# Trailing sums of the pooling branch: from PoolE to VectorE

## The diff under test

The additions, and the product that corrects the first 16 columns of the stream, leave PoolE's list and stand in VectorE's list at the mix that reads them. VectorE waits there for ScalarE's two copies, the halo and the mix before. Each addition waits for the one before through `sums`, now on VectorE alone. PoolE keeps the small copies of halo, history and pooling state, with a semaphore `tail_in` for the history.

```diff
# PoolE, at "pre"
-                    A, B = A_, B_
-                    e.tensor_tensor(out=A[:, :, 2:L], in0=Ui[:, :, 2:L], in1=Ui[:, :, 1:L - 1], op=ALU.add).then_inc(sums, 1)
-                    ns += 1
-                    if w >= 4:
-                        e.wait_ge(sums, ns)
-                        e.tensor_tensor(out=B[:, :, 4:L], in0=A[:, :, 4:L], in1=A[:, :, 2:L - 2], op=ALU.add).then_inc(sums, 1)
-                        ns += 1
...
# VectorE, at "mix"
-                    e.wait_ge(sums, sums_at[a])
+                    L = 432 if c < NCH - 1 else 464
+                    b0 = 2 * g
+                    Ui, A, B = U[:, it % 3, :, :], A_, B_
+                    e.wait_ge(*gone(("pu", it, g, 0, c)))
+                    e.wait_ge(*gone(("pu", it, g, 1, c)))
+                    e.wait_ge(halo, it + 1)
+                    if c == NCH - 1:
+                        e.wait_ge(tail_in, it // NCH + 1)
+
+                    if it:
+                        e.wait_ge(pu_mix, it)
+                    e.tensor_tensor(out=A[:, :, 2:L], in0=Ui[:, :, 2:L], in1=Ui[:, :, 1:L - 1], op=ALU.add).then_inc(sums, 1)
+                    ns += 1
+                    e.wait_ge(sums, ns)
+                    if w >= 4:
+                        e.tensor_tensor(out=B[:, :, 4:L], in0=A[:, :, 4:L], in1=A[:, :, 2:L - 2], op=ALU.add).then_inc(sums, 1)
+                        ns += 1
+                        e.wait_ge(sums, ns)
+                    if w >= 8:
+                        e.tensor_tensor(out=A[:, :, 8:L], in0=B[:, :, 8:L], in1=B[:, :, 4:L - 4], op=ALU.add).then_inc(sums, 1)
+                        ns += 1
+                        e.wait_ge(sums, ns)
+                    if w >= 16:
+                        e.tensor_tensor(out=B[:, :, 16:L], in0=A[:, :, 16:L], in1=A[:, :, 8:L - 8], op=ALU.add).then_inc(sums, 1)
+                        ns += 1
+                        e.wait_ge(sums, ns)
+                    if c == 0:
+                        e.tensor_tensor(out=F[:, :, 16:32], in0=F[:, :, 16:32], in1=invc[:, b0:b0 + 2, :], op=ALU.mult).then_inc(sums, 1)
+                        ns += 1
+                        e.wait_ge(sums, ns)
```

More of the change, by code:

```diff
@@ L334, in build_program @@
         sums = sem("sums")
+        tail_in = sem("tail_in")
         pu_mix = sem("pu_mix")
@@ L473, in _ @@
             e.dma_start(out=vst, in_=sv.rearrange("s t c -> t s c")).then_inc(st_in, 16)
-            ns = 0
             n_m = 0
@@ L488, in _ @@
                     it, g, c = a
-                    w, b0 = 2 << g, 2 * g
-                    L = 432 if c < NCH - 1 else 464
+                    b0 = 2 * g
                     Ui = U[:, it % 3, :, :]
@@ L494, in _ @@
                     if c == NCH - 1:
-                        e.tensor_copy(out=Ui[:, :, 400:464].rearrange("p j (s x) -> p j s x", s=2)[:, :, :, 0:16], in_=hist[:, b0:b0 + 2, :, :]).then_inc(sums, 1)
-                        ns += 1
+                        e.tensor_copy(out=Ui[:, :, 400:464].rearrange("p j (s x) -> p j s x", s=2)[:, :, :, 0:16], in_=hist[:, b0:b0 + 2, :, :]).then_inc(tail_in, 1)
                         e.tensor_copy(out=pout[:, b0:b0 + 2, 0, :], in_=Ui[:, :, 385:400]).then_inc(po_done, 1)
                         e.tensor_copy(out=pout[:, b0:b0 + 2, 1:3, :], in_=Ui[:, :, 400:464].rearrange("p j (s x) -> p j s x", s=2)[:, :, :, 17:32]).then_inc(po_done, 1)
-                        e.wait_ge(sums, ns)
                     if it < 19:
@@ L507, in _ @@
                             e.memset(U[:, (it + 1) % 3, :, 0:16], 0.0).then_inc(halo, 1)
-                    if it:
-                        e.wait_ge(pu_mix, it)
-                    e.wait_ge(halo, it + 1)
-                    A, B = A_, B_
-                    e.tensor_tensor(out=A[:, :, 2:L], in0=Ui[:, :, 2:L], in1=Ui[:, :, 1:L - 1], op=ALU.add).then_inc(sums, 1)
-                    ns += 1
-                    if w >= 4:
-                        e.wait_ge(sums, ns)
-                        e.tensor_tensor(out=B[:, :, 4:L], in0=A[:, :, 4:L], in1=A[:, :, 2:L - 2], op=ALU.add).then_inc(sums, 1)
[L518 to L531, removed]
                 elif kind == "br":
@@ L536, in _ @@
                     n_m += 1
[L539 to L543, removed]
         @block.scalar
@@ L661, in _ @@
         def _(e):
-            n_n = n_m = n_vo = 0
+            n_n = n_m = n_vo = ns = 0
             for kind, a, banks, blocks in steps:
@@ L701, in _ @@
                     e.wait_ge(e_exp, 4)
+                    e.wait_ge(cst, 16 * 4)
                     e.memset(E[0:64, 0, :, 64:128], 0.0).then_inc(e_done, 1)
```

## The computation

```python
def pool_branch(u, hist, start, pool_w, pool_scale):
    full = jnp.concatenate([hist.astype(u.dtype), u], axis=1).astype(jnp.float32)
    cs0 = jnp.pad(jnp.cumsum(full, axis=1), ((0, 0), (1, 0), (0, 0)))
    for g, w in enumerate(POOL_WINDOWS):          # windows 2, 4, 8, 16 on 4 channel groups
        ssum = cs0[..., POOL_HIST + 1:...] - cs0[..., POOL_HIST + 1 - w:...]
        means.append(ssum / cnt)                  # cnt = min(w, pos + 1)
    mixed = (jnp.concatenate(means, axis=-1) - u.astype(jnp.float32)).astype(u.dtype)
    mixed = jnp.einsum('bngc,gcd->bngd', mixed.reshape(B, N, N_POOL_GROUPS, POOL_GROUP), pool_w)
    return mixed.reshape(B, N, POOL_WIDTH) * pool_scale

a = (attn_o * silu(ag)) @ w_attn_br
p = (pool_o * silu(pg)) @ w_pool_br
y = x + (sigmoid(ma) * a + sigmoid(mp) * p) @ w_out
```

## Where the time went without the edit

| | before |
|---|---|
| median of 3 runs | 798.91 us (795.42 to 851.7) |
| the profiled execution | 794.01 us |
| its span on the slowest core | 792.5 us |
| TensorE busy in the span | 673.8 us (85%) |
| VectorE | 331.5 us (42%) |
| ScalarE | 336.1 us (42%) |
| PoolE | 181.5 us (23%) |

### Profiler output for the unedited kernel

One profiled execution on the slowest core, in us unless ns is written; L12 is line 12 of the kernel. 1 busy time (PEld: TensorE's weight loads), 2 busy tenths in 40 slices (PEclk: granted clock), 3 DMA queues, 4 the chain that ended last, 5 costly groups with the idle time before them and its releaser, 6 DMA issues.

```text
span 792.5 us, 12401 instructions; the slowest of 8 cores (787.4 to 792.5 us)
## 1 busy us (share of the span) xinstructions
PE 673.8 (85%) x3792; PEld 350.3 (44%) x3792; DVE 331.5 (42%) x509; ACT 336.1 (42%) x756; POOL 181.5 (23%) x213
## 2 busy tenths in 40 slices
PE   0288879999999966678866777699999999999998
PEld 0155545555555522223322322255555555555554
DVE  1145554410000059886898788612122222223333
ACT  3147776963333375566766677321111111110000
POOL 1200001000000036651255434222222322230100
PEclk9999999999999979788998899799999999999999
DMA  8963877212221200100100101293312320332334
GB/s 179 255 160 68 103 160 123 41 27 41 41 41 30 37 14 1 27 1 1 29 0 1 28 15 16 71 309 54 54 18 36 55 37 17 54 55 88 138 143 151
DMA packets 28927, 53.86 MB, mean 68 GB/s; under 512 B 2848, under 2 KB 15328, under 8 KB 28864
## 3 DMA queue, kind: packets, MB, share of 16 engines
q0 software_dynamic: 11936, 21.04, 17.0%
q1 hardware_dynamic: 16640, 30.33, 13.9%
q10 hardware_dynamic: 288, 1.70, 0.6%
HBM read 61.93 MB, written 12.64 MB: 94 GB/s over the span
## 4 chain that ended last, share of the span: by engine, by line
PE 62%; DVE 12%; ACT 11%; issue 10%; DMA 3%; SPq 1%; ACTq 0%; DVEq 0%
PE pb L791 56%; DVE arena L717 7%; DMA invc<-cINV 3%; ACT ga L577 3%; DVE gp L755 2%; ACT ga L579 2%; ACT arena L605 2%; PE pb L875 2%; DVE arena L727 1%; PE pb L880 1%; ACT arena L619 1%; PE pb L811 1%; ACT ga L553 1%; SPq L397 1%; PE pb L896 1%
## 5 line engine op out<-in xcount | busy, mean ns | idle before, releaser
L791 PE MATMUL pb<-hT,ring 128*128 128x416 bf16 x2000 | 386.5, 347 | 9.9 <-DVE gp L755 4.7
L791 PEld LDWEIGHTS pb<-hT,ring 128*128 128x128 bf16 x2000 | 195.2, 100 | 182.3 <-issue 40.5
L651 ACT ACTIVATE arena<-pb 128x416 bf16<-128x416 f32 x80 | 41.3, 517 | 212.7 <-PE pb L791 212.6
L764 DVE SCALAR_TENSOR_TENSOR arena<-arena,pb 128x416 f32<-128x416 bf16 x80 | 47.0, 587 | 176.8 <-PE pb L791 176.8
L458 POOL DMA_DIRECT2D ring<-wts x78 | 42.3, 545 | 284.2 <-PE pb L791 249.9
L717 DVE TENSOR_TENSOR arena<-arena 128x512 bf16<-128x512 bf16 (+2 forms) x140 | 100.6, 758 | 6.6 <-ACT arena L605 5.5
L605 ACT ACTIVATE arena<-pb 128x512 bf16<-128x512 f32 (+2 forms) x140 | 72.8, 552 | 53.4 <-DVE arena L717 52.0
L535 POOL TENSOR_TENSOR qm<-arena 128x416 bf16<-128x416 f32 x40 | 42.5, 1061 | 195.3 <-DVE arena L764 195.3
L791 PE MATMUL pb<-ga,ring 128*128 128x416 bf16 x320 | 62.8, 339 | 0.0
L791 PE MATMUL pb<-gp,ring 128*128 128x416 bf16 x320 | 62.8, 339 | 0.0
L857 PE MATMUL pb<-qm,arena 64*128 64x512 bf16 (+2 forms) x140 | 35.9, 391 | 24.9 <-ACT arena L605 24.7
(11 more groups left out here) (64 smaller groups left out, 555.4 us busy)
## 6 DMA issues: line engine op xcount, KB each, us to landing
ring<-wts POOLq DMA_DIRECT2D x78, 256.0 KB, 4.4
yT<-arena SPq DMA_DIRECT2D x40, 208.0 KB, 1.9
gp<-x SPq DMA_DIRECT2D x16, 512.0 KB, 16.6
arena<-xT SPq DMA_DIRECT2D x8, 832.0 KB, 13.9
scr<-ga SPq DMA_DIRECT2D x1, 3072.0 KB, 32.6
arena<-scr SPq DMA_DIRECT2D x4, 512.0 KB, 8.0
arena<-xT ACTq DMA_DIRECT2D x2, 832.0 KB, 6.8
ga<-ng POOLq DMA_DIRECT2D x1, 256.0 KB, 10.3
```

Source lines behind the costliest of these rows:

```text
L651: e.activation(out=th[:, n_m % 2, w, :], in_=pb[b][:, 0:CH], func=AF.Tanh, scale=0.5).then_inc(emptied[b], 1)
L764: e.scalar_tensor_tensor(out=tt[:, n_m % 2, w, :], in0=th[:, n_m % 2, w, :], scalar=1.0, in1=pb[b][:, 0:CH], op0=ALU.add, op1=ALU.mult).th ...
L791: ins = e.matmul(pb[b][:, 0:CH], lhsT=wb[:, kc, :], rhs=src[:, kc, cols(c)], start=(kc == 0), stop=(kc == 7))
```

## A guess before measuring

VectorE was taken to pace the attention and pooling stage: 57 us added against 44 to 55 us back, 2 to 13 us more, partly into idle time, 1 us counted on the end, giving 800 us, range 784 to 817 us.

## On the chip

Change in run time: +3.6%.

| | before | after |
|---|---|---|
| median | 797.44 us (5 runs) | 824.25 us (5 runs) |
| ratio | | 1.0357, 95% interval 1.0335 to 1.0379 |
| span, slowest core of the profiled run | 792.5 us | 821.5 us |
| VectorE busy in the span | 331.5 us | 332.0 us |
| last mix of the pooling branch starts at | 502.68 us | 529.10 us |

The kernel is 3.6% slower. Some runs of each kernel have one die slowed down as a whole; the ratios leave those out, and so does the 818.5 us given for the first experiment. Up to 285 us the traces agree (TensorE busy 228.97 and 227.67 us). Of the 29 us between the spans, 26.4 us have appeared by the last mix, so nearly the whole loss is in the attention and pooling stage, which now ends near 533 us.

What follows compares the result with a forecast made beforehand.

Steps and rivals of the forecast that it cites:

- The obstruction by PoolE: Attention and pooling stage: PoolE's additions slow VectorE's score multiplies (L717); removing them gives back 44 to 55 us.
- The cost of the additions: On VectorE in the attention and pooling stage: 50 float32 additions at 1.15 us each, 57 us added.
- the sum predicted for it: VectorE's balance in the attention and pooling stage, additions against removed obstruction: 2 to 13 us more.
- part of it goes into the 35 us that VectorE sits idle: Attention and pooling stage: part of VectorE's extra 2 to 13 us is absorbed by its 35 us of idle time.
- I count 1 us of it on the end: Kernel's end: 1 us counted, with bursts of 4.6 us in the first group delaying score multiplies ScalarE and TensorE await.
- The rival named in the prediction: Score chain: bursts land whole, obstruction partly hidden in waits; 57 us added, 35 saved, about 821 us; slower: chance 0.20.

Runs made afterwards that it cites:

- the first experiment: The changed kernel with the two gate products moved ahead of the additions and the mix in VectorE's list: 818.5 us, ratio 1.0302 to the kernel before.

## Afterwards

### Why the prediction was wrong

The forecast was no change, 800 us; 824.25 us were measured. The main cause is where the additions stand, not what they cost: in VectorE's list they form one row of up to four, joined by the mix (the mean minus the token) and the gate products (which empty the PSUM banks of the pooling matmul). While such a row runs, no score multiply of the attention (exponential times bias) can start: for 6.7 us from 320.25 us of its timeline, and nine times in the stage for over 6 us, against once before. With the same 50 additions on VectorE and none on PoolE, but one at a time between score steps, the kernel took 782.4 us.

- **The obstruction by PoolE: right, in kind and size.** It was put at 44 to 55 us of VectorE's time for the score multiplies; their busy time fell by 48.8 us, from 96.8 to 48.0 us. With the additions left out everywhere the kernel took 750.5 us, 5.5% less than before, so on PoolE they cost 44 us at the end of the kernel. That is near to the 49, but no run separates the obstruction in it from other effects of the additions.
- **The cost of the additions: right in size.** The estimate was 1.15 us each; in the row of four that begins at 320.25 us they start 1.15 to 1.16 us apart (1.05 us long). VectorE's busy time in the stage stayed at 185 to 186 us, and the sum predicted for it, plus 2 to plus 13 us with the waits between additions, held.
- **The step that failed: "part of it goes into the 35 us that VectorE sits idle", the bursts' delay against it, "I count 1 us of it on the end".** The prediction took a balance of VectorE's work for a balance of the kernel's time. Nothing went into idle time: VectorE's idle time in the stage grew from 35 to 63 us. Over the kernel without additions the changed kernel pays 72 us (1.0357 less 0.9451, of 795 us) for 57 us of additions.
- **The rival named in the prediction came near in its total, but not in its terms.** It had the bursts land whole on the score chain, 57 us added, and only 35 us saved because the obstruction was partly hidden: 22 us more, about 821 us. By the runs 72 us were added and 44 us saved. Its first half is the mechanism, priced too low; its second half did not happen.
- **Why a burst on PoolE was cheaper than the same burst on VectorE.** PoolE's additions held VectorE up as well, but a score multiply got through behind each. In VectorE's timeline before, while PoolE ran additions from 314.00, 315.75 and 317.50:

```profile
313.07 6.65 DVE L717 TENSOR_TENSOR arena<-arena 128x512 bf16<-128x512 bf16 x4
```

  Those are four score multiplies in 6.65 us; in the changed kernel there was none in 6.7 us. ScalarE, with three slots for its exponentials, then stands: 27 waits of up to 6.3 us after, 43 of up to 3.7 us before. The runs show that the place in the list, and not the amount of work, makes the loss.
- **The 72 us, taken apart by runs.** Spread singly without waits the additions cost 31 us (0.9845 less 0.9451). Waiting for each addition's end costs 9.5 us more (0.9964). Standing in one row, behind the gate products, costs 20 us more (1.0214). Standing ahead of mix and gate products costs the last 11 us (1.0357). The steps are differences of ratios, each uncertain by about 2 us.
- **What looked like the cause and was the smaller part.** TensorE's largest new wait was 39.7 us for the gate products, against 4.7 us before. With the gate products moved ahead of the additions and the mix that wait vanished and the kernel was still 3.0% slower than before (818.5 us); with mix and gate products both ahead it was 2.1% slower (811.4 us).
- **TensorE's granted clock** was lower where TensorE stood idle longer: 0.80 with 77 us idle in the stage of the profiled core, 0.86 before with 59 us, 0.87 with the additions spread and 51 us, 0.95 without them and 32 us. The busy time for the same matmuls was 170.9, 161.5, 159.1 and 145.7 us. Against the kernel before it explains little of the loss. Core 0 of the changed kernel had 0.85, and of the kernel before 0.86, and its last mix came 23 us later all the same (524.1 and 501.0 us); the cores at 0.80 were at most 6 us behind the others (528.1 to 529.1, against 523.0 to 527.9 us).
- **Left open.** How much of the 12 to 15 us by which the loss exceeds the additions is due to the clock, 0.95 without additions: no run held it fixed. Nor was it tried whether more slots for the exponentials would let ScalarE ride through a burst.

### What to carry to other kernels

When work moves onto an engine that runs its list in order, add up its busy time, but then ask what stands behind it: a long row of additions stalls the chain although no engine is busier. Here additions in twos cost 5 us over single ones, rows of up to four 29 us, of which 9.5 us are VectorE's waits for its own last addition; where the limit lies, and whether it goes with the neighbour's buffers, was not tried. Put such work in single pieces behind the steps that others wait for; here that turned a loss of 3.6% into a gain of 1.5%. And the largest entry in a list of waits names where a delay surfaces: move that one thing before calling it the cause.

### What the runs showed of the hardware

A semaphore wait of VectorE for its own last operation was not free. A float32 addition of 860 columns lasts 1.05 us either way; the next operation starts 0.96 us after it without the wait and, in the burst, 1.15 us with it, and with additions spread 54 such waits cost the kernel 9.5 us (ratios 0.9845 and 0.9964). In VectorE's timeline of the kernel with additions spread and the wait put back the gap stands behind the addition, here 1.29 us from start to start:

```profile
315.61 1.05 DVE L659 TENSOR_TENSOR arena<-arena 128x860 f32<-128x860 f32 x1
316.90 0.76 DVE L718 TENSOR_TENSOR arena<-arena 128x512 bf16<-128x512 bf16 x2 [0.24 <-DVE arena L659]
```

The Trainium skill, "VectorE: DVE Perf Modes", section "The DRAIN you can't avoid", reports eight copies in the same time with a semaphore after each as with one at the end, and says that "the semaphore costs nothing extra here". That does not carry over to this kernel, where the measurement decides.

PoolE's additions took 1.6 to 2.3 us where VectorE's took 1.05 us. They slowed two groups of VectorE's operations, both with two SBUF operands: 820 to 419 ns and 815 to 692 ns when they were gone, against 685 and 688 ns, 642 and 643 ns for the products with one operand in PSUM. The mix also reads two SBUF operands and did not change (1020 and 1024 ns), but it never ran beside them: it needs their result, and PoolE's next addition waits for it.
